# Gate logits leave their PSUM bank by a VectorE copy, and the tanh follows later in place

## What was changed

A gate job is evicted by a VectorE copy into its SBUF tile `gts` (f32). The tanh is a step of its own: ScalarE reads and writes that tile in place, two tiles later in attention, one job later in the drain, and in any case before the branch job that reads it. The waits on the tile's former use move from the tanh to the copy; the multiplication by the branch waits for a new semaphore. The entry `"gate": 1700` in `gap` is dropped, so 850 ns holds behind a gate too.

```diff
@@ -105,7 +105,7 @@
         self.ev_n = {"act": 0, "dve": 0}
         self.rr = 0
         self.attn = True
-        self.mix_n = 0
+        self.tanhs = []
         self.build()
 
     def add(self, *step):
@@ -263,6 +263,7 @@
         add = self.add
         self.project()
         add("attention")
+        tanh_q = []
         hooks = {}
         fq, prio, fnq, dq = [], [], [], []
         cur = [None, 0]
@@ -306,6 +307,16 @@
                 if not dq:
                     dq_t[0] = tile_no[0]
 
+        def flush_tanh(upto):
+            n = 0
+            for k, (o, t) in enumerate(tanh_q):
+                if upto(o, t):
+                    n = k + 1
+            for _ in range(n):
+                o, t = tanh_q.pop(0)
+                add("tanh", o)
+                self.tanhs.append(o)
+
         def finish(j):
 
             if j.kind == "u":
@@ -320,10 +331,12 @@
                     n += 1
                     k *= 2
                 dq.append((j, "pooled", 0, src))
-            elif j.kind == "tr":
+            else:
+                if j.kind == "br":
+                    flush_tanh(lambda o, t: (o["s"], o["fo"], o["br"]) == (j["s"], j["fo"], j["br"]))
                 self.evict(j)
-            else:
-                self.evict(j)
+                if j.kind == "gate":
+                    tanh_q.append((j, tile_no[0]))
             if j.kind == "br" and j["br"] == 1:
                 k, _ = self.ring_at[("fo", j["fo"], j["s"])]
                 ring_user[k] = j
@@ -349,7 +362,7 @@
             if k == 0 and j.kind == "out" and j["s"] > 1 and j["hf"] == 0 and j["blk"] == 0:
                 add("mix_in", j["s"] - 1, j)
 
-        gap = {"gate": 1700}
+        gap = {}
         chain = ("u", "pm")
 
         def pump(budget):
@@ -472,7 +485,7 @@
             for fo in range(9):
                 if fo < 8:
                     for br in range(2):
-                        j = Job("gate", 8, "act", s=s, fo=fo, br=br)
+                        j = Job("gate", 8, "dve", s=s, fo=fo, br=br)
                         if fo == 7 and br == 1:
                             j.post = after
                         out.append(j)
@@ -522,6 +535,7 @@
             if qp < NT:
                 add("qk", qp)
                 qp += 1
+            flush_tanh(lambda o, t: t <= i - 2)
             add("pv", i)
             if i + 1 < NT and TILES[i + 1]["diag"]:
                 add("tri", i + 1)
@@ -571,6 +585,7 @@
                  22: lambda: add("g2"), 20: lambda: h2(2), 8: lambda: h2(3)}
         cnt = 0
         while fq or prio:
+            flush_tanh(lambda o, t: True)
             drain_one()
             for _ in range(1 if last_dve[0] else 2):
                 lazy_step()
@@ -706,6 +721,7 @@
         hd, ms_ok, rs_ok, on_ok = sem("hd"), sem("ms_ok"), sem("rs_ok"), sem("on_ok")
 
         job_mm, ev_a, ev_d = sem("job_mm"), sem("ev_a"), sem("ev_d")
+        tanh_ok = sem("tanh_ok")
         pool_d, merge_ok, fold_d, gb_ok = sem("pool_d"), sem("merge_ok"), sem("fold_d"), sem("gb_ok")
 
         sq2, ss2, rs2, hb2, relu_ok = sem("sq2"), sem("ss2"), sem("rs2"), sem("hb2"), sem("relu_ok")
@@ -803,6 +819,7 @@
                 elif st[2] == "halo":
                     pool_before[(st[1]["s"], st[1]["g"])] = n - 1
         merge_at = {}
+        tanh_at = {j.num: n + 1 for n, j in enumerate(PLAN.tanhs)}
         n = 0
         for st in PLAN.steps:
             if st[0] == "ev" and st[1].kind == "br" and st[1]["br"] == 1:
@@ -1080,23 +1097,18 @@
                     e.wait_ge(sc_mm, t + 1)
                     e.activation(out=PT[t % NPT][:, c0:1024], in_=psum[:, 1024 * sp + c0:1024 * (sp + 1)],
                                  func=AF.Exp, scale=SCALE, bias=biasv[:, bc:bc + 1]).then_inc(exp_ok, 1)
+                elif k == "tanh":
+                    j = st[1]
+                    gt = gts[(j["fo"] % 2) * 2 + j["br"]]
+                    wait_ev(e, j)
+                    e.wait_ge(gb_ok, 1)
+                    e.activation(out=gt, in_=gt, func=AF.Tanh, scale=0.5,
+                                 bias=gbv[:, j["br"] * 8 + j["fo"]:j["br"] * 8 + j["fo"] + 1]).then_inc(tanh_ok, 1)
                 elif k == "ev" and st[1].by == "act":
                     j = st[1]
                     b = bank(j.bank)
                     e.wait_ge(job_mm, j.num + 1)
-                    if j.kind == "gate":
-                        gi = (j["fo"] % 2) * 2 + j["br"]
-
-                        if j["fo"] >= 2:
-                            e.wait_ge(merge_ok, merge_at[(j["s"], j["fo"] - 2)])
-                        elif j["s"] < 3:
-                            e.wait_ge(merge_ok, merge_at[(j["s"] + 1, j["fo"] + 6)])
-                        else:
-                            e.wait_ge(job_mm, ev_u[(3, 3)].num + 1)
-                        e.wait_ge(gb_ok, 1)
-                        e.activation(out=gts[gi], in_=b, func=AF.Tanh, scale=0.5,
-                                     bias=gbv[:, j["br"] * 8 + j["fo"]:j["br"] * 8 + j["fo"] + 1]).then_inc(ev_a, 1)
-                    elif j.kind == "u":
+                    if j.kind == "u":
                         if j["g"]:
                             e.wait_ge(pool_d, pool_end[(j["s"], j["g"] - 1)])
                         e.activation(out=uT[:, :, 16:144], in_=b.rearrange("p (b t) -> p b t", t=128), func=AF.Copy).then_inc(ev_a, 1)
@@ -1354,7 +1366,16 @@
                     j = st[1]
                     b = bank(j.bank)
                     e.wait_ge(job_mm, j.num + 1)
-                    if j.kind == "halo":
+                    if j.kind == "gate":
+
+                        if j["fo"] >= 2:
+                            e.wait_ge(merge_ok, merge_at[(j["s"], j["fo"] - 2)])
+                        elif j["s"] < 3:
+                            e.wait_ge(merge_ok, merge_at[(j["s"] + 1, j["fo"] + 6)])
+                        else:
+                            e.wait_ge(job_mm, ev_u[(3, 3)].num + 1)
+                        e.tensor_copy(out=gts[(j["fo"] % 2) * 2 + j["br"]], in_=b).then_inc(ev_d, 1)
+                    elif j.kind == "halo":
                         e.tensor_copy(out=uh[:, j["g"], :], in_=b[:, 0:256]).then_inc(ev_d, 1)
                     elif j.kind == "u":
                         if pool_before[(j["s"], j["g"])]:
@@ -1368,7 +1389,7 @@
                     elif j.kind == "br":
                         fo, br = j["fo"], j["br"]
                         gi = (fo % 2) * 2 + br
-                        wait_ev(e, gate_jobs[(j["s"], fo, br)])
+                        e.wait_ge(tanh_ok, tanh_at[gate_jobs[(j["s"], fo, br)].num])
                         e.scalar_tensor_tensor(out=gts[gi], in0=gts[gi], scalar=1.0, in1=b, op0=ALU.add, op1=ALU.mult).then_inc(ev_d, 1)
                         if br == 1:
                             wait_ev(e, j)
```

## The computation

```python
h = rmsnorm(x, norm1_g)
u, q, k, v, gl = split(h @ w_in)              # x: (2, 8192, 1024); gl: 2 x 1024 gate logits
ya = causal_multiscale_pool(u, pool_w, pool_scale) @ w_branch_a
q, k = rmsnorm(q), rmsnorm(k)                 # per head of 64
yb = differential_attention(q, k, v, lam) @ w_branch_b
g = sigmoid(gl + gate_b).reshape(B, S, 2, D)
merged = g[:, :, 0] * ya + g[:, :, 1] * yb
x = x + merged @ w_out
h2 = rmsnorm(x, norm2_g)
return x + square(relu(h2 @ w_ff1)) @ w_ff2
```

## Where the time went without the edit

| | before |
|---|---|
| median of 3 runs, us | 1667.9 (1665.01 to 1673.94) |
| profiled execution, us | 1667.75; span of its slowest core 1664.9 |
| TensorE busy | 1553.6 us (93%) |
| ScalarE busy | 988.3 us (59%) |
| VectorE busy | 627.0 us (38%) |
| GpSimd busy | 66.6 us (4%) |
| TensorE in the chain that ended last | 81% |
| tanh L1097 | 64 x 684 ns = 43.7 us |
| TensorE busy in 1040 to 1080 us / 1080 to 1120 us | 35.57 / 33.56 us of 40 |

### Profiler output for the unedited kernel

The page is one execution under the profiler, slowest core; times in us unless marked ns, Lnnn a source line. Parts: engine busy times, 40 slices in busy tenths (PEclk is TensorE's granted clock), DMA queues, the critical chain, the costliest instruction groups (busy, mean ns, idle before and its releaser), DMA issues.

```text
span 1664.9 us, 34630 instructions; the slowest of 8 cores (1657.6 to 1664.9 us)
## 1 busy us (share of the span) xinstructions
PE 1553.6 (93%) x12112; PEld 953.7 (57%) x12112; DVE 627.0 (38%) x1161; ACT 988.3 (59%) x1398; POOL 66.6 (4%) x109
## 2 busy tenths in 40 slices
PE   5899999989999898999999999889999999999999
PEld 2444444458888686777677676644444444444444
DVE  4555555541344433212303324456543151250320
ACT  5767667769999797888788787742232040130220
POOL 0000000000000000000100001001010000000000
PEclk9999999999999999999999999999999999999999
DMA  9446654316545434324643115557381211201102
GB/s 294 126 111 143 148 140 119 117 49 141 129 96 135 113 71 107 79 65 107 174 102 111 68 51 178 186 177 202 127 279 63 74 54 44 83 26 60 42 13 76
DMA packets 65268, 186.56 MB, mean 112 GB/s; under 512 B 23040, under 2 KB 23680, under 8 KB 62720
## 3 DMA queue, kind: packets, MB, share of 16 engines
q1 hardware_dynamic: 60272, 154.86, 30.2%
q0 software_dynamic: 4832, 29.50, 9.5%
HBM read 178.17 MB, written 48.37 MB: 136 GB/s over the span
## 4 chain that ended last, share of the span: by engine, by line
PE 81%; ACT 6%; issue 4%; DMA 4%; DVE 3%; SPq 0%; ACTq 0%; DVEq 0%
PE psum L1503 14%; PE psum L1520 14%; PE psum L1613 13%; PE psum L1606 13%; PE psum L1562 6%; PE psum L1470 4%; PE psum L1589 3%; PE psum L1456 3%; PE psum L1575 3%; ACT arena L1081 2%; PE psum L1476 2%; PE psum L1549 2%; PE psum L1444 2%; ACT arena L1039 1%; DMA arena<-wch 1%
## 5 line engine op out<-in xcount | busy, mean ns | idle before, releaser
L1081 ACT ACTIVATE arena<-psum,arena 128x1024 bf16<-128x1024 f32 (+3 forms) x640 | 602.8, 990 | 111.2 <-PE psum L1503 105.8
L1503 PE MATMUL psum<-arena 128*128 128x256 bf16 x2176 | 343.1, 273 | 20.3 <-ACT arena L1081 17.7
L1520 PE MATMUL psum<-arena 128*128 128x129 bf16 x4352 | 356.1, 221 | 5.1 <-DVE arena L1256 2.6
L1520 PEld LDWEIGHTS psum<-arena 128*128 128x128 bf16 x4352 | 297.7, 98 | 32.0 <-issue 11.5
L1503 PEld LDWEIGHTS psum<-arena 128*128 128x128 bf16 x2176 | 197.3, 97 | 119.9 <-issue 38.9
L1126 ACT ACTIVATE arena<-psum 128x512 f32<-128x512 f32 x128 | 75.9, 597 | 317.6 <-PE psum L1606 301.1
L1606 PE MATMUL psum<-arena 128*128 128x512 bf16 x1024 | 223.6, 379 | 0.0
L1613 PE MATMUL psum<-arena 128*128 128x512 bf16 x1024 | 221.7, 379 | 0.0
L1613 PEld LDWEIGHTS psum<-arena 128*128 128x128 bf16 x1024 | 100.2, 98 | 120.8
L1606 PEld LDWEIGHTS psum<-arena 128*128 128x128 bf16 x1024 | 99.7, 98 | 118.0
L1562 PE MATMUL psum<-arena 128*128 128x512 bf16 x512 | 136.1, 384 | 13.9 <-DMA arena<-wch 8.0
(11 more groups left out here) (91 smaller groups left out, 1187.2 us busy)
## 6 DMA issues: line engine op xcount, KB each, us to landing
arena<-xkv SPq DMA_DIRECT2D x64, 512.0 KB, 5.5
arena<-wch SPq DMA_DIRECT2D x32, 768.0 KB, 5.7
w_b<-w POOLq DMA_DIRECT2D x32, 512.0 KB, 6.0
arena<-w_b SPq DMA_DIRECT2D x32, 512.0 KB, 12.1
arena<-x1s SPq DMA_DIRECT2D x32, 512.0 KB, 3.9
arena<-w_gc SPq DMA_DIRECT2D x16, 512.0 KB, 5.8
arena<-xkv SPq DMA_DIRECT2D x32, 256.0 KB, 5.0
x1s<-arena POOLq DMA_DIRECT2D x32, 256.0 KB, 4.3
```

The source lines that it names most:

```text
L1081: e.activation(out=PT[t % NPT][:, c0:1024], in_=psum[:, 1024 * sp + c0:1024 * (sp + 1)], func=AF.Exp, scale=SCALE, bias=biasv[:, bc:bc + 1 ...
L1503: ins = e.matmul(bank(2 * sp + i // 2)[:, 256 * (i % 2):256 * (i % 2) + 256], lhsT=KTg[g][:, h, r * 128:(r + 1) * 128], rhs=Qz[idx % 2][:, ...
L1520: ins = e.matmul(bank(4 + a // 3)[:, 129 * (a % 3):129 * (a % 3) + 129], lhsT=PT[t % NPT][:, a * 128:(a + 1) * 128], rhs=Vg[g][:, r, h * V ...
```

## Measured

The edit cost 0.79% of the run time.

The changed kernel took 1680.54 us in the median against 1669.32 us: ratio 1.0079, 95% interval 1.0068 to 1.0091, slower by 11 to 13 us. The medians are over all runs, and the ratio is over fast runs alone, so two slow runs of the kernel before (1715.9 and 1840.86 us) raise its median but not the ratio. The profiled execution took 1680.64 us.

A forecast was written before the change was run, and what follows sets the result against it. The prediction took TensorE, from tile 256 on, as the bound. Its terms, 5 us gained from exponential waits, 4 us lost behind gates and 1 us lost at a barrier, summed to 0: 1666 us, between 1656 and 1676.

The forecast's parts named there:

- at 0.1 us each: In attention, some 40 gates each make TensorE wait 0.1 us for the copy's eviction: 4 us lost.
- The discount for overlap: In attention, part of the 0.34 us wait behind a gate falls where TensorE waits for the exponential anyway: 0.1 us each.
- The gain: Fewer free tiles in attention cut TensorE's exponential waits of 13.9 us: 5 us back, half by drawing gates from the drain.
- 1 us more lost: In the third quarter of the heads, jobs end at a barrier and free tiles only move to the end: 1 us.
- The copy's price: VectorE's copy of 512 columns out of PSUM estimated at 0.65 us, from 0.51 us for 387 columns.
- The other terms: VectorE takes the copies in its stride in the drain; free tiles at the third quarter's barrier cost 1 us.
- The rival on the other side: 47 gates each pay 0.34 us, copies queue behind VectorE's softmax epilogue: 16 us lost, 5 back, 1678 us; slower, chance 0.18.

## Looking back

### Why the prediction was wrong

The forecast was no change, 1666 us between 1656 and 1676 us; measured were 1680.5 us, slower by 0.79%.

**The main cause.** Side jobs (gate logits, branch and output projections) are put between the attention tiles, a few matmuls at a time, and share one PSUM bank there. With the gap behind a gate cut from 1700 to 850 ns, the next side job follows one tile after a gate and finds that bank still being emptied. TensorE then stands still: from one pair of side matmuls to the next it took 1.83 us where 1.32 us is undisturbed. With the gap of 1700 ns put back and nothing else, the changed kernel took 1665.95 us. With the gap kept short and the copy cut to 64 of 512 columns, so that the eviction took 0.23 instead of 0.69 us, it took 1665.48 us.

**The step that failed: "at 0.1 us each".** The prediction priced the wait of some 40 gates at 0.1 us each, 4 us in all, because part of it would fall where TensorE waits for the exponential anyway. The trace of before already showed more. The prediction counted 0.34 us of idle time behind an eviction of 0.69 us, before a gate's first pair of matmuls at 712.37 us; the side pair before that one is

```profile
710.54 0.59 PE L1575 MATMUL psum<-arena 128*128 128x512 bf16 x2
```

and from 710.54 to 712.37 it is 1.83 us, 0.51 us more than undisturbed. The short copy took 13.6 us out of attention (482.3 to 468.7 us, medians of the cores), over three times the 4 us. In the traces of both kernels 30 starts lie one tile behind a gate; the distances from the last pair of the gate to these starts sum to 55.2 us with the full copy and to 43.0 us with the short one, on every core, which is 0.41 us each. Ten starts two tiles behind a gate gave another 2.6 us (20.3 to 17.7 us). The discount for overlap was wrong: with these waits gone, TensorE's waits for the exponential stayed at 8.5 us in attention, so the traces show no part of them covered by a wait for the exponential.

**The gain was there in the waits, but hardly in the time.** The prediction gave back 5 us, since fewer tiles without side work would leave TensorE fewer waits for the exponential, and half of it was to come from work drawn out of the drain. TensorE's waits for the exponential fell from 13.9 to 8.5 us, as large as forecast. With the gap put back they still fell to 9.6 us, and with only the gap taken out and the tanh still evicting they fell to 8.6 us: either part of the change goes with most of the fall, and which of them does it in the changed kernel stays open. Attention and drain together gained less than the waits, 575.0 us before against 572.7 us with the gap put back and 572.6 us with the short copy. So the sum, worked out from the two stretches, is 2.4 us gained and 13.7 us lost (572.6 to 586.3 us), 11.3 us slower, where the prediction had 5 us gained, 4 us lost and 1 us more lost.

About two and a half channel blocks (two gates and two branches each) did leave the drain, but without a gain: from the kernel with the gap put back to that with the short copy the drain got 13.6 us shorter (117.5 to 103.9 us) and attention 13.5 us longer (455.2 to 468.7 us). With the waits gone, filling the tile behind a gate with side work or leaving it free made no difference (572.6 and 572.7 us). A tile without side work was not lost time here, since TensorE was busy with attention in it.

**The copy's price was slightly low.** It was estimated at 0.65 us from a group mean of 0.51 us that mixed two shapes; the 387-column form alone takes 0.556 us, and the copy took 0.692 us. That changes little.

**The other terms.** VectorE took the copies without harm to the rest: its attention time rose from 133 to 160 us with the gap kept, and the time did not rise. The prediction put 1 us on the third group of heads, where the side jobs would end at a barrier and tiles without side work only move to the end. In the order of the programs that is so in the second group, with 42 such tiles in both; in the third they fell from 48 to 36. No run tells this 1 us apart. In the drain, letting the tanh evict again gave 1680.88 us, no change.

**The rival on the other side** was that each of 47 gates pays the full 0.34 us and copies queue behind the softmax epilogue, 1678 us. That gates pay in full is what happened, but that its time came close is partly luck: it had more starts than the 30 that lie one tile behind a gate, and a lower price than their 0.41 us. Queueing was not needed: at the start traced, VectorE had been idle for 4.30 us before the copy.

**What the copy itself is worth.** Taking the gap out of the kernel before, with the tanh still evicting, gave 1682.3 us, about what the copy gave. Both evictions take 0.68 to 0.69 us and both left a pitch, the distance between the two starts, of 1.83 to 1.86 us. So the change replaced an eviction by one of the same length and then gave it less time.

The Trainium skill ("Perfetto Trace Analysis", section Matmuls) advises that independent matmul groups rotate through different PSUM banks, so that the eviction of one overlaps the matmuls of the next. The drain, where jobs go round eight banks, agrees: with an eviction of 0.23 instead of 0.69 us it took 103.9 against 104.0 us. In attention the scores hold four banks and the value products three, and no run here gave the side jobs more than the one that is left.

### What to carry to other kernels

Where several jobs share one buffer, price the next job's start by the whole chain from the last write through the eviction to the next write, and set it against the work that lies between; if that work is shorter, the difference is lost at each start. Slack in which the limiting engine does other useful work is no loss and not worth filling. When a change moves an operation and also retunes a spacing, judge the two apart: here the moved tanh was harmless, and the spacing cost everything.

### What the runs showed of the hardware that was not expected

The idle time listed before an instruction understates what a wait costs TensorE. The profile lists 0.34 us idle, but the start came 0.51 us late. The difference of 0.17 us is the tail of the last matmul: a group of eight value matmuls is listed with 0.62 us, but when nothing is waited for the next group starts 0.45 us after it (730.07 to 730.52 in the timeline of the changed kernel) and overlaps the tail. In a wait the tail is bare, yet counts as busy. TensorE's busy time in attention also rose by more than the work that moved, 19.9 us on the two cores shown against 13.1 us; the tails are at most part of that, and no run separates the rest.

A VectorE copy of 128x512 f32 out of PSUM (0.69 us) is as long in the profile as a ScalarE tanh of the same data (0.68 us), and the tanh in place on SBUF took 0.72 us.
